# Four modulation products moved to the feed-forward stages, and 32 convolution taps done by TensorE over shifted copies

**Profiler page.** The page is one execution under the profiler, slowest core; times in us unless marked ns, Lnnn a source line. Parts: engine busy times, 40 slices in busy tenths (PEclk is TensorE's granted clock), DMA queues, the critical chain, the costliest instruction groups (busy, mean ns, idle before and its releaser), DMA issues.

```text
span 2909.4 us, 49265 instructions
## 1 busy us (share of the span) xinstructions
PE 2834.8 (97%) x17526; PEld 2397.2 (82%) x17526; DVE 1543.6 (53%) x2789; ACT 1273.1 (44%) x2515; POOL 270.3 (9%) x249
## 2 busy tenths in 40 slices
PE   7999999999999999999999999999999999999998
PEld 7978799799787997888887546788887888877998
DVE  5566575655675756532335796423335233367655
ACT  4455554554555445522233434423324233246544
POOL 0001220000022200000001762000000000001000
PEclk9999999999999999999999999999999999999999
DMA  7566266565562755633332783423324233235553
GB/s 253 181 180 240 88 214 184 175 193 188 171 242 73 229 183 179 199 100 93 105 98 84 252 305 106 138 86 114 100 62 145 87 101 105 69 116 173 162 186 107
DMA packets 238876, 441.20 MB, mean 152 GB/s; under 512 B 26336, under 2 KB 28384, under 8 KB 238048
## 3 DMA queue, kind: packets, MB, share of 16 engines
q1 hardware_dynamic: 237568, 432.36, 46.6%
q0 software_dynamic: 1120, 6.29, 0.6%
HBM read 437.50 MB, written 1.05 MB: 151 GB/s over the span
## 4 chain that ended last, share of the span: by engine, by line
PE 89%; DVE 5%; POOL 2%; DMA 2%; ACT 1%; issue 1%; SPq 0%; POOLq 0%; DVEq 0%; ACTq 0%
PE ps L846 88%; DMA raw<-weights 2%; DVE low L2180 1%; DVE hidden L2183 1%; DVE zl L2183 1%; POOL hidden L2942 1%; ACT hidden L1623 1%; POOL hidden L2905 1%; PE ps L1557 0%; DVE neg_max L2580 0%; DVE x L2186 0%; PE ps L1349 0%; DVE hidden L2180 0%; POOL hidden L2940 0%; POOL low L2889 0%
## 5 line engine op out<-in xcount | busy, mean ns | idle before, releaser
L846 PE MATMUL ps<-zh,low 128*128 128x256 f32 (+1 forms) x4160 | 1379.4, 332 | 40.5 <-DVE low L2180 27.2
L846 PE MATMUL ps<-zl,high 128*128 128x256 f32 (+1 forms) x4160 | 1367.2, 329 | 0.0
L846 PE MATMUL ps<-zh,high 128*128 128x256 f32 (+1 forms) x4160 | 1366.8, 329 | 0.0
L2180 DVE TENSOR_TENSOR low<-raw,high 128x512 fp32r<-128x512 f32 x1256 | 845.0, 708 | 453.3 <-ACT high L1623 443.9
L1623 ACT ACTIVATE high<-raw 128x512 fp32r<-128x512 f32 x1296 | 762.7, 626 | 587.3 <-PE ps L846 511.6
L846 PEld LDWEIGHTS ps<-zh,low 128*128 128x128 f32 x4160 | 794.0, 191 | 147.8 <-issue 49.6
L846 PEld LDWEIGHTS ps<-zh,high 128*128 128x128 f32 x4160 | 794.3, 191 | 68.9
L846 PEld LDWEIGHTS ps<-zl,high 128*128 128x128 f32 x4160 | 794.6, 191 | 67.0 <-issue 0.7
L2180 DVE TENSOR_TENSOR hidden<-gated,ps 128x256 f32<-128x256 f32 (+3 forms) x176 | 91.4, 519 | 578.9 <-ACT gated L1623 578.9
L1623 ACT ACTIVATE gated<-ps 128x256 f32<-128x256 f32 (+2 forms) x176 | 81.5, 463 | 507.7 <-PE ps L846 507.7
L846 PE MATMUL ps<-low,zh 128*128 128x512 f32 (+3 forms) x544 | 196.1, 361 | 0.0
(11 more groups left out here) (214 smaller groups left out, 1777.3 us busy)
## 6 DMA issues: line engine op xcount, KB each, us to landing
raw<-weights SPq DMA_DIRECT2D x1634, 256.0 KB, 3.2
hidden<-norms POOLq DMA_DIRECT2D x4, 1024.0 KB, 6.5
cst<-consts SPq DMA_DIRECT2D x1, 1773.0 KB, 12.5
x<-x_in SPq DMA_DIRECT2D x1, 1024.0 KB, 5.8
x<-tokens_in POOLq DMA_DIRECT2D x1, 1024.0 KB, 13.0
x<-ctx_in POOLq DMA_DIRECT2D x1, 1024.0 KB, 6.1
out<-hidden SPq DMA_DIRECT2D x4, 256.0 KB, 2.4
```

The costliest lines, as they stand in the source:

```text
L846: return nc.tensor.matmul(out, lhsT, rhs, start=first, stop=last, **kw)
L2180: return nc.vector.tensor_tensor(out, a, b, op)
```

**Starting point.**

| | before |
|---|---|
| measured, median of 3 | 2911.9 us |
| the profiled execution: its own time, span | 2911.18 us, 2909.4 us |
| PE (TensorE matmul) busy | 2834.8 us, 97% |
| DVE (VectorE) busy | 1543.6 us, 53% |
| ACT busy | 1273.1 us, 44% |
| POOL busy | 270.3 us, 9% |
| moved by DMA | 441.20 MB, 152 GB/s |
| granted TensorE clock | 0.996 |

**Reference program.**

```python
# first stack, in each of its two layers, twice ("ffn1" and "ffn2"), D_FF = 2752
h = 0.5 * (silu(x @ w_gate) * (x @ w_up)) @ w_down
...
# second stack, in each layer: nine modulation vectors for x and for the context
m_lat = silu(c) @ ada_w[i] + ada_b[i]          # (1024,) @ (1024, 9*1024)
m_ctx = silu(c_ctx) @ ada_w[i] + ada_b[i]
...
# second stack, layer 0 only, on x and on the context
def conformer_conv(h, pw1_w, pw1_b, dw_w, dw_b, ln_g, ln_b, pw2_w, pw2_b):
    a = h @ pw1_w + pw1_b
    u, g = split(a, 2, axis=-1)
    u = u * sigmoid(g)
    u = depthwise_conv(u, dw_w, width=31, centred) + dw_b     # each channel by itself
    u = layer_norm(u) * ln_g + ln_b
    return silu(u) @ pw2_w + pw2_b
```

**Change tried.** Of the 18 modulation products of the convolution stage four go to the four feed-forward stages of the first stack, one to each: its first four quarters are used after column tile 9, the others after tile 13, and it is turned at tile 16. In the convolution, tiles 1 and 2 lose one each and the tail loses two. TensorE now does 12 taps of tile 6 and 20 of tile 7, VectorE 16 fewer, and ACT and POOL 4 fewer (tile 7). For them, each tile's 32-channel group is copied four times by DMA, shifted by 0 to 3 tokens, into the four 32-row strips of a buffer; a matmul of 128 rows by 32 columns then sums four taps of 32 channels, and four such matmuls fill the four strips of the result. The 16 copies of a tile are issued by ACT when the tile is gated. The tap matrices come from a new input; ACT made the diagonal ones before.

```diff
-SIDES = (0, 6, 8, 8, 8, 8, 8, 9)
+SIDES = (0, 6, 8, 8, 8, 8, 8, 5)
...
-CONV_FILLS = ((0, 0), (0, 1), (1, 1), (1, 1), (1, 1), (1, 1), (1, 1), (1, 1))
-TAIL_FILLS = 5
-PE_TERMS = {6: 4, 7: 8}
-CONV_BATCHES = (4, 4, 4, 6)
+CONV_FILLS = ((0, 0), (0, 0), (0, 1), (1, 1), (1, 1), (1, 1), (1, 1), (1, 1))
+TAIL_FILLS = 3
+FFN_FILLS = (9, 13)
+PE_TERMS = {6: 12, 7: 20}
+CONV_BATCHES = (4, 4, 6)
...
# stream(), ffn(key)
+            if halved and t in FFN_FILLS:
+                part = FFN_FILLS.index(t)
+                _, m, g, _, _ = fills.pop() if part else fills[-1]
+                yield ("ada_half", m, (g, 4 * part, 4 * part + 4), 4, True)
...
+def lay_taps(inp):
+
+    w = inp["conv_dw_w_2"][0]
+    out = []
+    for n, terms in PE_TERMS.items():
+        own = w[SIDES[n]:SIDES[n] + terms, n * P:n * P + P].reshape(terms // 4, 4, 4, 32)
+        a = np.zeros((4, 32, terms // 4, 4, 32), np.float32)
+        for ch in range(32):
+            a[:, ch, :, :, ch] = own[..., ch].transpose(1, 0, 2)
+        out.append(a.reshape(P, terms * 32))
+    return np.concatenate(out, axis=1)
...
+        def rep_size(n):
+            return S + 2 * PAD + S + PE_TERMS[n] - 4
+
+        def rep_of(n, i):
+
+            w = rep_size(n)
+            if n == max(PE_TERMS):
+                return zh[:].rearrange("p a s -> p (a s)")[:, w * i:w * i + w]
+            return h_split[:].rearrange("p a b s -> p (a b s)")[:, w * i:w * i + w] if i < 3 else q_low[:].rearrange("p a s -> p (a s)")[:, 0:w]
...
# PE, ffn
+                        if t in FFN_FILLS:
+                            part = FFN_FILLS.index(t)
+                            if part == 0:
+                                if self.last_pair:
+                                    pe.wait_ge(tokens_copied, 4)
+                                    self.last_pair = False
+                                self.turn_rows(7)
+                            self.fill_rows(6, range(4 * part, 4 * part + 4))
+                        if t == FFN_FILLS[1] + 3:
+                            self.turn_rows(7)
                     self.seen(hidden_ready, FT)
+                    self.fills_out()
...
# PE, conv
-                def term(i):
-
-                    n, t = by_pe[i]
-                    if t == SIDES[n]:
-                        pe.wait_ge(conv_taken, taken - KT + n + 1)
-                    pe.wait_ge(weight_spread, i + 1)
-                    m = self.mm(ps[:, 2 * (n % 2) + 1, :], spread_w[i], conv_in[:, n, :, t:t + S], t == SIDES[n], t == SIDES[n] + PE_TERMS[n] - 1)
-                    if t == SIDES[n] + PE_TERMS[n] - 1:
-                        m.then_inc(terms_ready, 1)
+                def terms(n):
+
+                    pe.wait_ge(taps_landed, 16)
+                    pe.wait_ge(shifts_landed[n], 16 * 16)
+                    for m in range(PE_TERMS[n] // 4):
+                        for i in range(4):
+                            a = rep_of(n, i)
+                            moving = bass.AP(a.tensor, a.offset + 4 * m, [list(a.ap[0]), [S + 2 * PAD, 2], [1, S]])
+                            at = TERM_AT[n] + 128 * m + 32 * i
+                            o = self.mm(ps[32 * i:32 * i + 32, 2 * (n % 2) + 1, :], taps[:, at:at + 32], moving, m == 0, m == PE_TERMS[n] // 4 - 1,
+                                        skip_group_check=True)
+                    o.then_inc(terms_ready, 1)
 
                 for f in range(TAIL_FILLS):
-                    for half in range(2):
-                        if half == 0:
-                            self.turn_rows(7)
-                        self.fill_rows(6, range(4 * half, 4 * half + 4))
-                        for i in range(2 * (2 * f + half), min(2 * (2 * f + half) + 2, len(by_pe))):
-                            term(i)
+                    self.turn_rows(7)
+                    self.fill_rows(6)
+                    if f == 0:
+                        terms(KT - 2)
+                terms(KT - 1)
...
# ACT, conv
+                def shifts(n):
+
+                    w = rep_size(n)
+                    for i in range(4):
+                        src, dst = conv_in[32 * i:32 * i + 32, n, 0, :], rep_of(n, i)
+                        for j in range(4):
+                            own = bass.AP(src.tensor, src.offset + SIDES[n] + j, [list(src.ap[0]), [1, w]])
+                            nc.scalar.dma_start(dst[32 * j:32 * j + 32, :], own).then_inc(shifts_landed[n], 16)
+
+                nc.scalar.dma_start(taps, taps_in).then_inc(taps_landed, 16)
...
                     act.wait_ge(conv_taken, seen.now(conv_taken) + n + 1)
+                    if n in PE_TERMS:
+                        shifts(n)
                     for t in range(SIDES[n]):
...
-                    for i in range(len(by_pe) * (n - 1) // (KT - 2), len(by_pe) * n // (KT - 2) if n < KT - 1 else 0):
-                        m, t = by_pe[i]
-                        self.f(spread_w[i], c("ident"), ACT.Copy, scale=w[:, m, t:t + 1]).then_inc(weight_spread, 1)
```

More of the change, by code:

```diff
@@ L169, in stream @@
 def stream():
+    fills = [("ada", l, g, 8, True) for l in range(DEPTH) for g in range(GROUPS)][::-1]
     def ffn(key):
@@ L184, in tiles @@
         yield from (("tile", key, t, 2, False) for t in range(n))
-    fills = [("ada", l, g, 8, True) for l in range(DEPTH) for g in range(GROUPS)][::-1]
     for l in range(DEPTH):
@@ L245, in fill_batches @@
     kinds = ["conv" if kind == "up_half" else "ada" for kind, _, part, *_ in stream()
-             if kind in ("ada", "up_half") or kind == "ada_part" and part[1] == 0]
+             if kind in ("ada", "up_half") or kind in ("ada_part", "ada_half") and part[1] == 0]
     before = kinds.index("conv")
@@ L335, in lay_weights @@
             parts = [w[:, 4 * t[1]:4 * t[1] + 4, t[0] * P:t[0] * P + P].reshape(P, -1)]
-        elif kind == "ada_part":
+        elif kind in ("ada_part", "ada_half"):
             parts = [once("ada", key, lambda: by_k(inp["ada_w_2"][key]))[:, t[1]:t[2], t[0] * Q:t[0] * Q + Q].reshape(P, -1)]
@@ L395, in now, with build @@
         return self.at.get(sem.name, 0)
-def build(nc, weights, consts, norms, x_in, tokens_in, ctx_in, out, n_quarters):
+def build(nc, weights, consts, taps_in, norms, x_in, tokens_in, ctx_in, out, n_quarters):
     place, width = columns()
@@ L496, in build @@
         side = carve(KT * 2 * (S + 2 * PAD) + KT * 512, 4, 512)
-        spread_w = [block_kv[:].rearrange("p a b -> p (a b)")[:, P * i:P * i + P] for i in range(8)] + [std[:, P * i:P * i + P] for i in range(4)]
-        spread_w += [carve(KT * 2 * (S + 2 * PAD) + KT * 512 + 4 * 512 + P * i, P) for i in range(4)] + [vc_diag[:, P * i:P * i + P] for i in range(2)]
-        by_pe = [(n, SIDES[n] + i) for n in PE_TERMS for i in range(PE_TERMS[n])]
+        taps = block_kv[:].rearrange("p a b -> p (a b)")
+        TERM_AT = {n: 32 * sum(v for m, v in PE_TERMS.items() if m < n) for n in PE_TERMS}
+        def rep_size(n):
[5 more added lines that the diff above has]
+            return h_split[:].rearrange("p a b s -> p (a b s)")[:, w * i:w * i + w] if i < 3 else q_low[:].rearrange("p a s -> p (a s)")[:, 0:w]
         side_before = [sum(SIDES[:n]) for n in range(KT)]
@@ L574, in build @@
         side_added = sem("side_added")
-        weight_spread = sem("weight_spread")
+        taps_landed = sem("taps_landed")
+        shifts_landed = {n: sem(f"shifts_landed{n}") for n in PE_TERMS}
         terms_ready = sem("terms_ready")
@@ L912, in ffn @@
                             self.turn_pair(3)
-                            self.last_pair = False
                         pe.wait_ge(hidden_ready, h0 + max(t - 3, 0))
@@ L1698, in ffn @@
                         n = 2 if t == FT - 1 else 4
-                        for _ in range(n):
-                            self.high()
+                        self.ahead(n)
                         self.q += n
@@ L1710, in ffn @@
                             first_split(t - 6)
+                        if t in FFN_FILLS:
+                            self.q += 4
+                            if t == FFN_FILLS[1]:
+                                self.filled(ps[:, 6, :])
+                        if t == FFN_FILLS[1] + 1:
+                            self.take_rows()
                 else:
@@ L1749, in fill, with filled @@
                 self.q += KT
-                self.rows_at, self.rows = self.q, ps[:, rows, :]
+                self.filled(ps[:, rows, :])
+            def filled(self, rows):
+                self.rows_at, self.rows = self.q, rows
                 self.in_batch += 1
@@ L2211, in ffn @@
                         n = 2 if t == FT - 1 else 4
-                        for _ in range(n):
-                            self.low()
+                        self.ahead(n)
                         self.q += n
@@ L2222, in ffn @@
                             first_split(t - 7)
+                        if t in (FFN_FILLS[0] + 1, FFN_FILLS[1] + 4):
+                            self.take_cols(7)
+                        if t in FFN_FILLS:
```

(7 more changed lines are left out.)

**Effect.** The edit cost 0.54% of the run time.

The changed kernel takes 2928.59 us (median of 4 runs, 2927.95 to 2930.03) against 2911.8 us of before: the ratio is 1.0054, 95% interval 1.0042 to 1.0066. It is 16.8 us slower; the forecast was 2903 us with a range of 2892 to 2913.

The account below looks back on a forecast made before the run. The prediction took the feed-forward stages as bound by TensorE and the convolution by a loop of products, gates, taps and weight transfers. 2911.9 - 22 (convolution) + 13.5 (feed-forward) = 2903.4 us; predicted 2903 us, range 2892 to 2913.

Parts of the forecast that it names:

- The price of the feed-forward stages: First block's four feed-forward stages, bound by TensorE: moved product halves and a turn add 3.3 us each, about 13.5 us.
- the gates would come 8 to 14 us earlier: Convolution: 32 fewer weight quarters and shorter TensorE terms, with the waits, bring the gates 8 to 14 us earlier.
- the 11.4 us of the forecast: Convolution: the part of its 22 us shortening added to the 10.6 us of VectorE taps.
- the one on the taps: Last two convolution tiles: VectorE does 16 fewer taps at 0.664 us, saving 10.6 us on the path to the statistics.
- take back some: Convolution: issuing 32 transfers on ACT and their landing among weights reduce the gain, unpriced but held within the range.
- The strongest way to the other side: ACT's issues and late copies delay the last two tiles 10 us; each feed-forward stage loses another microsecond: 2917 us.
- not 22: Convolution: predicted to end 22 us earlier in all, 10.6 + 11.4 us.

**Why the prediction was wrong.**

**The main cause.** The change is 16.8 us slower because it adds 15.0 us to the stages before the convolution and gets nothing back in the convolution, where the 32 shifted copies cost about 14.5 us and most of the VectorE time that they save wasn't what set the end. With the copies issued behind ACT's taps the kernel took 2922.19 us (1.0028 of before), with copies of a quarter of the bytes 2923.03 us (1.0035), with both 2914.03 us (1.0002, interval 0.9992 to 1.0011) against 2928.59 us (1.0054) of the change; the kernels with short copies leave out three quarters of the copied data. The convolution, from the first gated value to the subtraction behind the statistics, was 168.9 us with the change (168.0 us before), 162.0 us with the copies behind the taps, and 154.4 us when they were short as well: 6.9 us for the order, 7.6 us for the bytes. That isn't the whole price, since the short copies still occupy ACT and a quarter of the bytes.

**The price of the feed-forward stages was right.** The prediction put 3.3 us on each of the four, 13.5 us in all (four times 3.3 is 13.2), as TensorE has no idle time there. The chain of waits showed steps of 3.0, 3.7, 3.5 and 3.6 us, 13.9 us together, and 15.0 us by the first gate of the convolution.

**That the gates would come 8 to 14 us earlier was about right for the moved products.** With only the products moved, the gates of tiles 2 to 7 came 7.6 to 9.0 us earlier relative to the first, and the convolution was 10.4 us shorter, against the 11.4 us of the forecast. That pays for less than the 14.0 us which this kernel's first gate came later, and the kernel took 2916.55 us, 1.0013 of before (1.0004 to 1.0023). So even this half, taken alone, loses a little.

**The step that failed is the one on the taps.** The prediction counted 16 VectorE taps, 10.6 us, in full as gain, "all on the path to the statistics", and left the copies without a price: they would "take back some", within the range. Three things stood in its place.

- *ACT.* The 16 copies of a tile are issued one by one by ACT, 0.64 us each, so 10.3 us, ahead of its own taps of that tile. POOL adds those taps up and makes the remainders of weight quarters between them, and these free the slots of the weight ring. So tile 7's last quarters came late: TensorE waited 10.8 us for weights, VectorE 12.4 us for the gate, and where the gate of tile 6 had come 8.1 us earlier relative to the first gate than before, that of tile 7 came 1.3 us later. Issued behind the taps, the same copies left the gate of tile 7 10.0 us earlier.
- *The transfers.* In the tail the DMA engines had no room: weights took 96.2% of them from 1715 to 1760 us before. With the taps alone changed and their copies issued behind ACT's taps, the same 45 us carried the same 15.3 MB, but 2.13 MB of them were copies, and a weight quarter landed 7.6 us after its issue and no longer 5.1 us. The gates came as before there, and the last products still ended some 9 us later.
- *The path.* In the kernel before the 16 taps were not on it. TensorE set the end: VectorE's last sums were done 1.7 us before the last statistics matmuls, which started right behind TensorE's other work. With the products moved, TensorE did wait for VectorE, but 5.3 us and not 10.6. And the new terms of tile 7 (4.8 us) stand behind TensorE's last products and no longer between them: with the taps alone changed and ACT out of the way, VectorE waited 20.5 us for them. Putting the terms elsewhere wasn't tried.

With the taps alone changed the kernel took 2933.95 us (1.0069, interval 1.0052 to 1.0086), so this half alone costs at least about as much as the whole change. That two products fewer in the tail leave the copies more room is the likely reason, and isn't shown by itself. How much the taps bring with copies that cost nothing stays open; with short ones issued behind ACT's taps the convolution was 3.1 us shorter than with the moved products alone, not 10.6, and TensorE stood idle only 0.83 us for the last of these copies.

**The strongest way to the other side was named with the right mechanism and too small.** It had ACT's issues and the late landing hold the last two tiles back by 10 us, and another microsecond lost in each feed-forward stage, with 2917 us. The hold-up was measured at 14.5 us, and it came on top of a gain that was 13.6 us (168.0 to 154.4) even with the short copies, not 22; the extra microsecond didn't come.

**Copies and weights shared the DMA engines.** The copies were issued by ACT and the weights by SP, and yet what the one moved the other lacked: 2.13 MB in the 45 us named above. The Trainium skill, "DMA: Bandwidth & Descriptors", section "Issuing engines are not separate DMA queues", states that transfers issued by different engines run on the same 16 DMA engines and interleave; the traces agree (the weights' landing time went from 5.1 to 7.6 us). It also says that the time to initiate a DMA "is usually small relative to the DMA itself". For a single copy this holds here, with 0.64 us of issue and a median of 2.0 to 6.8 us to landing; sixteen in a row on an engine with other work were 10.3 us, and not small.

**What to carry to other kernels.**

A transfer that moves data to save arithmetic has two prices beside its latency: the issuing engine's time, per transfer and not per byte (here 0.64 us), and its share of DMA engines that may be full just there. Price both in the stage where they fall, and ask what the issuing engine does for others in that time: here it fed POOL, POOL freed weight slots, and TensorE waited. Before counting saved instructions of an engine as gain, look in the profile at which engine ends last and by how much; here it was TensorE, waiting for weights, with VectorE done 1.7 us ahead of it.

**What the runs showed that was not expected.**

The issue time of a copy didn't depend on its bytes: 16 copies of 69.8 KB took ACT 10.27 us, 16 of 16 KB 10.15 us.

After the wait of 10.8 us TensorE also ran slower for a while. Its timeline in the changed kernel:

```profile
1730.59 1.92 PE L875 MATMUL ps<-raw,cs 128*32 128x512 f32 x2 [10.76 <-DMA raw<-weights]
...
1733.03 0.63 PE L875 MATMUL ps<-zl,high 128*128 128x512 f32 x1
1733.45 0.63 PE L875 MATMUL ps<-zh,high 128*128 128x512 f32 x1
...
1735.76 0.40 PE L875 MATMUL ps<-zh,high 128*128 128x512 f32 x1
1735.99 0.39 PE L875 MATMUL ps<-zh,low 128*128 128x512 f32 x1
```

and the stretch right after the wait, with the granted clock before the DMA share:

```profile
1730.00:1735.00 5.00, 4.41 (x8) 2.27 (x9) 0.00 (x0) 0.00 (x0) 3.06 (x3) 0.50 0.96 298
```

The granted clock was 0.50, the lower level of 1.2 GHz, after TensorE had stood idle for 10.8 us; matmuls followed each other at 0.43 us and not 0.23. From the two modulation matmuls to the eighth matmul behind them it took 4.9 us, where with the copies behind ACT's taps, at full clock, it took 2.7 us. So the low clock cost about 2.2 us here, small beside the wait itself.
